# Reordering the head norms, projection steps and block choice in the attention stream of a decoder layer

### What does this kernel compute?

```python
h = rms_norm(x, g_mix); proj = h @ w_in            # q, k, v of both mixers, two gates
qa, ka, qb, kb = rms_norm over each head of 64      # "head norms"
y_a = softmax(q.k/8 - slope*dist, window 128, with sinks) @ v      # 16 q heads, 2 kv heads
y_b = softmax over own block of 256 (causal) and the top 3 past blocks,
      chosen by q . mean(k_block), @ v                             # MoBA, 16 heads
merged = sigmoid(gate_a) * (y_a @ w_up_a) + sigmoid(gate_b) * (y_b @ w_up_b)
x = x + merged @ w_out;  x = x + moe(rms_norm(x, g_ffn))   # top-1 group, top-2 experts
```

### What does the change do?

From the attention units on, a norm's square goes into the list of later parts (so it is queued behind the unit's exponential), and so does its Ln, as an entry of its own. The projection steps of a segment are spread over all its units (over 38 of 40 in MoBA) and counted by the unit whose score comes next, where before they were done after len - 4 units. The steps of the block choice (gate, two maxima, mask, two transposes) stand between single V steps, where before most stood between whole V jobs or behind them. The first MoBA projection is cut among the sliding-window segments by cost, at ends of jobs.

```diff
@@ headnorm
-        put("norm_square", i=i, job=job["job"], bank=job["bank"], width=width)
+        def square():
+            put("norm_square", i=i, job=job["job"], bank=job["bank"], width=width)
+        def inv():
+            put("norm_ln", i=i, width=width)
         def sums():
             put("norm_sum", i=i, width=width, free=bank2_free[0])
             bank2_free[0] = ("norm_ln", i + 1)
+            if not n["stream"]:
+                inv()
...
-        defer(lambda: None)
-        defer(sums)
+        if n["stream"]:
+            defer(square)
+            defer(lambda: None)
+            defer(sums)
+            defer(inv)
+        else:
+            square()
+            defer(lambda: None)
+            defer(sums)
         bank_serial[job["bank"]] = defer(scale)
@@ moba_jobs
-        gs = [call_job(fn, c) for c, fn in gate_steps(p)]
-        vj = [v_job(g, t0) for g, t0 in vjobs]
-        if not vj:
-            vj = [call_job(lambda: None, 1.5) for _ in range(4)]
-        jobs.append(vj[0])
-        for i, gj in enumerate(gs):
-            if 1 + i < len(vj):
-                jobs.append(vj[1 + i])
-            else:
-                jobs.append(call_job(lambda: None, 0.8))
-            jobs.append(gj)
-        jobs += vj[1 + len(gs):]
-        return jobs
+        cuts = [1 + 4 * i for i in range(7)]
+        steps = flatten(jobs)
+        between = flatten([v_job(g, t0) for g, t0 in vjobs]) or [(0.45, [lambda: None])] * 13
+        chain = dict(zip((3, 5, 6, 8, 10, 12), gate_steps(p)))
+        for i, step in enumerate(between):
+            if i % 4 == 0:
+                cuts.append(len(steps))
+            steps.append(step)
+            if i in chain:
+                steps.append((chain[i][0], [chain[i][1]]))
+        return steps, cuts
@@ stream
-                units.append((u, seg, total * min(1.0, (i + 1) / (len(us) - depth - 1.0))))
+                units.append((u, seg, total * min(1.0, (i + 1) / (len(us) - (2.0 if len(us) > 8 else 0.0)))))
...
-        for i, (u, seg, upto) in enumerate(units):
+        cur = 0
+        for i, (u, _, _) in enumerate(units):
             u["PV"]()
             if i + depth < m:
-                nseg = units[i + depth][1]
-                if nseg != seg and pos_[seg] >= 0:
-                    fill(seg, 1e9)
+                coming, seg, upto = units[i + depth]
+                if seg != cur:
+                    fill(cur, 1e9)
                     flush_to(pushed[0])
-                    pos_[seg] = -1
-                units[i + depth][0]["S"]()
-            if pos_[seg] >= 0:
-                fill(seg, upto)
+                    cur = seg
+                coming["S"]()
+                fill(cur, upto)
@@ the segments of the sliding window
-    cutn = [round(nj * (x + 1.6) / 9.2) for x in range(7)] + [nj]
+    steps0, cuts0 = moba_jobs(0)
+    total0, done0 = sum(c for c, _ in steps0), 0
...
     for p in range(8):
-        swa_jobs += (swa_q_jobs(p + 1) if 0 < p < 7 else []) + job0[(cutn[p - 1] if p else 0):cutn[p]]
+        steps = flatten(swa_q_jobs(p + 1)) if 0 < p < 7 else []
+        while done0 < len(steps0) and (p == 7 or done0 not in cuts0 or sum(c for c, _ in steps0[:done0]) < total0 * (p + 1.6) / 9.2):
+            steps.append(steps0[done0])
+            done0 += 1
+        segs.append((swa_units(p), steps))
@@ scalar_attention
-            elif kind == "norm_sum":
+            elif kind == "norm_ln":
```

More of the change, by code:

```diff
@@ L500, in attention_plan @@
     put("exp_sinks")
-    job0 = moba_jobs(0)
-    nj = len(job0)
-    cutn = [round(nj * (x + 1.6) / 9.2) for x in range(7)] + [nj]
-    swa_jobs, bounds = [], []
+    n["stream"] = 1
+    steps0, cuts0 = moba_jobs(0)
+    total0, done0 = sum(c for c, _ in steps0), 0
+    segs = []
     for p in range(8):
-        swa_jobs += (swa_q_jobs(p + 1) if 0 < p < 7 else []) + job0[(cutn[p - 1] if p else 0):cutn[p]]
[L508 to L515, removed]
+        steps = flatten(swa_q_jobs(p + 1)) if 0 < p < 7 else []
[3 more added lines that the diff above has]
+        segs.append((swa_units(p), steps))
     def early_loads():
@@ L519, in attention_plan @@
     for p in range(8):
-        jobs = moba_jobs(p + 1) if p < 7 else []
+        jobs = moba_jobs(p + 1)[0] if p < 7 else []
         if p == 0:
-            jobs = [call_job(lambda: None, 1.0), call_job(lambda: put("ones_1"))] + jobs
+            jobs = jobs[:5] + [(0.0, [lambda: put("ones_1")])] + jobs[5:]
         if p == 7:
-            jobs = [call_job(lambda: None, 1.0), call_job(early_loads, 0.1), call_job(lambda: None, 1.0)]
-        segs.append((moba_units(p), flatten(jobs)))
+            jobs = [(1.0, [lambda: None]), (0.1, [early_loads]), (1.0, [lambda: None])]
+        segs.append((moba_units(p), jobs))
     stream(segs)
```

### What did one profiled run look like?

One profiled execution on the slowest core, in us unless ns is written; L12 is line 12 of the kernel. 1 busy time (PEld: TensorE's weight loads), 2 busy tenths in 40 slices (PEclk: granted clock), 3 DMA queues, 4 the chain that ended last, 5 costly groups with the idle time before them and its releaser, 6 DMA issues.

```text
span 1794.1 us, 29712 instructions; the slowest of 8 cores (1776.1 to 1794.1 us)
## 1 busy us (share of the span) xinstructions
PE 1576.2 (88%) x11198; PEld 1030.3 (57%) x11198; DVE 773.7 (43%) x1211; ACT 678.4 (38%) x1148; POOL 143.3 (8%) x282
## 2 busy tenths in 40 slices
PE   2787888999999899899999999999579898998995
PEld 2453445656656665544444446888466666666762
DVE  4654444343433333221211222244417665765775
ACT  4665565655565465811111110133212332223221
POOL 0010202002002100011111100001010010010100
PEclk9897898999999999999999999999889999999998
DMA  9559996998998999647777735334489799697995
GB/s 247 207 81 114 118 118 97 115 113 114 114 116 107 116 114 123 165 112 127 129 137 129 118 71 167 121 118 120 82 179 243 182 214 251 158 226 195 224 253 215
DMA packets 56353, 266.96 MB, mean 149 GB/s; under 512 B 9360, under 2 KB 9616, under 8 KB 48080
## 3 DMA queue, kind: packets, MB, share of 16 engines
q0 software_dynamic: 27168, 152.06, 59.2%
q1 hardware_dynamic: 29040, 112.92, 18.8%
HBM read 408.61 MB, written 73.40 MB: 269 GB/s over the span
## 4 chain that ended last, share of the span: by engine, by line
PE 72%; DVE 10%; DMA 6%; issue 6%; ACT 4%; DVEq 0%; ACTq 0%; another core or an unknown queue 0%; SPq 0%
PE psum L983 13%; PE psum L1110 12%; PE psum L1214 7%; PE psum L1130 6%; PE psum L1116 6%; PE psum L995 6%; PE psum L1227 5%; DMA arena<-wbf 5%; DVE arena L1762 3%; PE psum L1090 3%; PE psum L1063 2%; PE psum L1179 2%; DVE arena L1722 2%; PE psum L1150 2%; ACT arena L1316 1%
## 5 line engine op out<-in xcount | busy, mean ns | idle before, releaser
L983 PE MATMUL psum<-arena 128*128 128x512 bf16 x1072 | 275.4, 396 | 4.3 <-DMA arena<-win 2.2
L1214 PE MATMUL psum<-arena 128*128 128x224 bf16 x2048 | 219.9, 261 | 14.7 <-DMA arena<-wbf 10.4
L1110 PE MATMUL psum<-arena 128*128 128x512 bf16 x1024 | 226.2, 379 | 0.0
L1214 PEld LDWEIGHTS psum<-arena 128*128 128x128 bf16 x2048 | 197.8, 99 | 46.9 <-issue 19.3
L1356 ACT ACTIVATE arena<-psum 128x512 bf16<-128x512 f32 x320 | 174.1, 572 | 77.4 <-PE psum L1063 63.6
L1110 PEld LDWEIGHTS psum<-arena 128*128 128x128 bf16 x1024 | 100.2, 98 | 120.6
L983 PEld LDWEIGHTS psum<-arena 128*128 128x128 bf16 x1072 | 104.4, 101 | 113.1 <-issue 29.1
L1516 DVE SCALAR_TENSOR_TENSOR arena<-psum,arena 64x512 bf16<-64x512 f32 (+1 forms) x121 | 90.6, 749 | 148.5 <-ACT arena L1325 147.6
L1762 DVE TENSOR_TENSOR arena<-psum,arena 128x1024 f32<-128x1024 f32 x128 | 149.8, 1220 | 6.4 <-PE psum L1239 5.0
L1227 PE MATMUL psum<-arena 128*128 128x512 bf16 x512 | 124.2, 394 | 18.7 <-DVE arena L1744 7.1
L1440 ACT ACTIVATE arena<-psum,arena 64x512 bf16<-64x512 f32 x128 | 87.3, 682 | 124.2 <-PE psum L1227 123.4
(11 more groups left out here) (166 smaller groups left out, 1807.5 us busy)
## 6 DMA issues: line engine op xcount, KB each, us to landing
wbf<-wexp POOLq DMA_DIRECT2D x108, 512.0 KB, 47.2
arena<-wbf SPq DMA_DIRECT2D x108, 512.0 KB, 12.6
arena<-wexp POOLq DMA_DIRECT2D x84, 512.0 KB, 10.5
arena<-win POOLq DMA_DIRECT2D x58, 512.0 KB, 10.8
arena<-xs SPq DMA_DIRECT2D x24, 1024.0 KB, 11.3
arena<-wobf SPq DMA_DIRECT2D x18, 1024.0 KB, 5.9
wobf<-wo POOLq DMA_DIRECT2D x8, 1024.0 KB, 64.3
arena<-wup POOLq DMA_DIRECT2D x16, 512.0 KB, 12.1
```

The lines of the kernel that those rows point to most:

```text
L983: r = e.matmul(PS(s["bank"], 0, s["width"]), lhsT=wslot[slot][:, k, :], rhs=rhs, start=(k == 0), stop=(k == 15))
L1110: r = e.matmul(PS(bank), lhsT=wt[:, k, :], rhs=hTo[:, k, tl:tl + 512], start=(k == 0), stop=(k == 15))
L1214: r = e.matmul(PS(bank, f * 256, f * 256 + 4 * CAP), lhsT=Wv[:, k, :], rhs=X[:, k, e4 * 4 * CAP:(e4 + 1) * 4 * CAP], start=(k == 0), stop= ...
```

### How fast was the old version?

| | |
|---|---|
| median of 3 runs | 1798.14 us (1795.36 to 1798.4) |
| profiled execution: its own time, span of its slowest core | 1795.76 us, 1794.1 us |
| TensorE matmul busy | 1576.2 us, 88% of the span |
| VectorE, ScalarE busy | 773.7 us (43%), 678.4 us (38%) |
| chain that ended last, by engine | PE 72%, DVE 10%, DMA 6%, issue 6%, ACT 4% |

### Faster or slower?

New time over old: 0.997, so close to no change.

The changed kernel takes 1793.26 us in the median, against 1797.8 us for the kernel before in the same series: a ratio of 0.997 with a 95% interval of 0.9958 to 0.9982, some 5 us less. The forecast was 1773 us. The profiled execution took 1791.86 us and spans 1790.2 us on its slowest core, core 4.

A forecast was written before the change was run, and what follows sets the result against it. TensorE was taken as attention's bound, its waits as what could be won: 18 + 7 + 11 + 4 - 7 = 33 us, counted as 25, giving 1773 us, between 1750 and 1796, with a 0.82 chance of faster by over 0.2%.

The forecast's parts named there:

- 18 for the norm sum: Attention, norm sum's wait on the square: 24.0 us in 46 waits, of which 18 us were to come off.
- 7 for the transposes: Block choice: the selection's transposes wait 8.3 us, to fall by about 7 as V steps stand between mask and transposes.
- nothing for the gate: Block choice: the gate's 7.1 us of waits stay, as a V eviction still precedes the copy it waits for.
- the DMA share is already 0.89 to 1.01 there: Attention: with this DMA share, and removed waits usually returning as others, 25 us were counted on instead of 33.
- the way to a slower kernel of 1805 us: Attention: weight conversions no longer fit, projections wait for weights, flushes add to that; 1805 us, chance of slower 0.08.
- Spreading the steps: Sliding-window part: projection steps spread over eight units instead of the first four, 11 us off.
- 4 for the clock: Sliding-window part: 4 us more off for the clock, beside the 11 us for spreading projection steps.
- 7 for flushed norms: Segments end with a job whose norm is flushed at once; seven such boundaries at about 1 us each, 7 us back.
- the masked exponential: Sliding-window part: four of eight units, without projection steps, were said to wait for it, 12.0 and 10.5 us.
- a whole projection step stands between: Attention, TensorE's queue: norm sum, before queued after one PV and one score, gets a projection step ahead; 18 us off.

### Why was the prediction wrong?

The direction held, the size did not: about 5 us of the 25 expected.

**The main cause of the small gain is 30 conversions of expert weights that run beside the projections' weights.** They share GpSimd's queue and the DMA engines with them in the sliding-window part. A segment's share (one weight load and five conversions, 512 KB each, at 115 to 119 GB/s) takes 26 to 27 us, and TensorE's stalls for weights stand 27 us apart. The change made the part shorter for the engines but not for these transfers: 18 us of the PV's waiting for VectorE went (23.8 to 5.3 us), and 21 us of waiting for weights came in its place (2.2 to 23.6 us; 100 to 310 us, slowest core). With those conversions cut to an eighth, the same kernel took 1760.44 us, 2.05% below the kernel before instead of 0.3%, and the part 155.9 us instead of 187.8. The kernel before with the same cut stayed at 1793 to 1800 us, so it is the new order that these transfers hold back, not both orders alike.

Two steps of the forecast failed. Its sum was 33 us, taken down to 25: 18 for the norm sum, 7 for the transposes, nothing for the gate, and 11 + 4 - 7 = 8 in the sliding window. Measured in the slowest cores, the norm sum's waits grew by 2.6 us, the transposes' fell by 6.2, the gate's grew by 5.5, and the sliding window gave 2.1. So in the forecast's own terms the norm sum is the largest miss; but what held back most time, 32 us, was in none of its terms.

**The first step that failed: "the DMA share is already 0.89 to 1.01 there", so 25 of 33 us.** The forecast saw the full engines (1.01 is the sliding window's share, 0.89 MoBA's) and took a flat quarter off, for this and for waits that return. The conversions as a limit stood only in its tail, as the way to a slower kernel of 1805 us: the projections did come to wait for weights, but it took back only what was won. A share near one over a stretch sets its least length; it is not a surcharge: from 115 to 265 us the kernel before moved 17.89 MB, the changed one 17.85, both at 119 GB/s, and the last stall for weights in the part ended at 268.8 us before and 267.9 after. Read in that way, the forecast for this part would have been small, as the measured 2.1 us is.

**Spreading the steps, sized at 11 us and 4 for the clock, less 7 for flushed norms.** As far as the runs show, the mechanism was right and too small by far: with the conversions cut, the whole change took 34 us off the part (189.9 to 155.9), and from 115 to 265 us the granted clock was 0.98 there, 0.88 before and 0.91 in the changed kernel. The spreading was not run alone. One line was misread: of the 22.5 us put down to the masked exponential, 10.5 us were waits for VectorE to scale a finished block's output, which frees its PSUM bank; both kinds fell. The 7 us for flushes do not show: the norm sum's waits in this part were 5.4 us before and 4.7 with the conversions cut.

**The second step that failed: the norm sum, 18 us off.** The forecast said that afterwards "a whole projection step stands between" square and sum. It does not. A finished job now puts five entries in the list (square, empty, sum, Ln, scaling), and with more than four the stream takes two at the unit's end. The square and the empty entry go together, and the sum is again the first thing after the next score: 42 sums stand right behind a MoBA score where 36 did, and the waits went from 24.0 to 26.6 us. One more empty entry put the sums behind a projection step; the wait fell to 3.2 us and the kernel to 1777.19 us, near the 1773 forecast. So the size was about right (23.4 us of waits went, some 13 us reached the end), but the change as made does not contain it.

**The block choice.** The transposes' waits fell by 6.2 us, near the 7 forecast. That "the gate's own 7.1 us stay" failed: the gate now waits 12.6 us in eight places as before, with up to 1.9 us in one. No run was made on this alone, so its cause stays open.

**What was not settled.** Cutting the conversions took away both the transfers ahead of the weights in their queue and their traffic on the engines; which of the two delays a load was not told apart. With 18 conversions moved to the gates' part, a load that SyncE issued, so not behind them in GpSimd's queue, took up to 55.0 us beside them (at most 11.5 in the changed kernel), which speaks against the order alone. No run had both the conversions cut and the norm sum put right.

### What carries over to other kernels?

When a stage's engines are rescheduled, work out the stage's DMA work in bytes over its measured GB/s first: transfers that just fit hardly show in the waits (2.2 us here) and become the next limit the moment the stage is shorter. Before counting a wait as removed, follow the queue of the waiting engine entry by entry in the new order, with the rule that empties the deferred list included. And transfers that are moved out of a full stage have to be followed to the place where they run and to the loads beside them there: here 35 us won in one part became one wait of 42.1 us in another, where 16 moved conversions were issued in one go ahead of the output projection's weights.

### What did the runs show of the hardware?

In the sliding-window part (115 to 300 us, kernel before, all cores), where nearly all transfers are casts of f32 to bf16 issued from GpSimd, a core moved 110 to 118 GB/s, counted in bytes written, with the engines' share at 0.93 to 0.97. In the same kernel the stretch from 720 to 750 us moved 226 GB/s at a share of 0.93, with other transfers running. In the run with one more empty entry in the norm's list, cores that ran the same program differed by 28 us at the end of MoBA's scores (714.6 to 742.6 us), with 0 to 16.6 us of waiting for weights, though they had begun that part within 6 us of each other.
